# A hybrid SSM and attention block on eight cores: the first chunk of x split first, row swaps by DMA, and a convolution moved ahead

## Chip, cores and metric

The kernel runs on the 8 cores of one Trainium2 chip. Every core runs the same program on its own 128 of the 1,024 tokens, with the tokens before them as context. The metric is the device time in microseconds (us) of the slowest core; lower is better.

## What is computed

One layer: an RMSNorm and one combined projection feed a Mamba-2 scan (with a causal convolution of width 4 on x, B and C) and a sliding-window attention with rotary embedding on the first quarter of each head; both outputs are projected and added to x; then comes an RMSNorm and a gated feed-forward part with a convolution of width 3. All in float32, 1,024 tokens, width 1,024. Cut to the parts that the change touches:

```python
h = rmsnorm(x, norm_mix[i])
proj = h @ w_in[i]
z, xbc, dt_raw, q, k, v = jnp.split(proj, splits, axis=-1)
xbc = jax.nn.silu(causal_dwconv(xbc, conv_w[i], conv_b[i]))
q = partial_rope(rmsnorm(q.reshape(...), q_norm[i]), positions)
k = partial_rope(rmsnorm(k.reshape(...), k_norm[i]), positions)
# partial_rope: rot = [x1*cos - x2*sin, x2*cos + x1*sin, the rest]; x1, x2 are 8 dims of a head each
```

## The kernel before

Everything is kept with channels on the 128 partitions and tokens along the free axis. The order of work is written out by hand for each engine; engines meet at semaphores. SP issues all DMAs, in one queue: small tables (`vec`, `cst`, `wdt`, `pos`), x in four chunks of 256 tokens, and the weights as 114 units of 128x1024 in the order in which TensorE (PE) uses them. A unit goes to one of 8 slots at first, and waits until the unit before it in its slot is used.

**The opening.** `chunk(i)` names the i-th chunk to be loaded. i = 0 is the last 256 tokens of the context, the only ones that q, k, v, C and z need; it lands in `x_first`, and `scale_x` on VectorE (DVE) writes it with the norm's gain to `x_sb`. i = 1, 2, 3 are the first, second and third quarter of the context. For each chunk ScalarE (ACT) squares it (`square_x`, L416), DVE folds the squares (`halve_x`, L739 to L741), PE sums them over partitions with a matrix of ones (`sum_x`, L1187), ACT takes the root (`x_root`, L434) and DVE inverts it (`invert_rms`, L755). Each chunk is also split in a high and a low half of reduced precision, `h_high` on ACT (L427, L429) and `h_low` on DVE (L748, L750), which go to `hT`. `hT`, `x_first` and later tiles share memory. Meanwhile PE multiplies pairs of weight units with the last chunk: `windows(p)`, p = 0 to 6 for k, v, C and four pairs of q (L1157), 16 products each, which the profile counts as 32 instructions; `take(p)` on DVE copies each result out (L767, L774), and `windows(p)` from p = 4 waits for `take(p - 4)`, since there are four banks. `dt_chunk(i)` (L1293) makes one more small projection of each chunk.

**The blocks.** Then PE works through ten blocks b = 0 to 9 of B and x channels: `block_half(b, n)` (L1335), 24 products with 512 columns, for the first 512 tokens (n = 0: chunks i = 1 and 2) and the others (n = 1: chunks i = 3 and 0). Their weights are split into `w_hi` by ACT (`split_hi`, L408) and `w_lo` by DVE (`split_lo`, L725). `take_half` (L897), `conv_begin` on ACT (L470), `convolve` on DVE (L902) and `silu_x` on ACT (L475) make the convolution of a block; `turn_block` (L1346) turns it on PE in the next block. Between the halves stand the small parts of scan and attention. For the rotary embedding PE multiplies k and q with the matrix `pair`, which swaps rows: `k_pairs` (L1210, in b = 1) and `q_pairs` (L1224, in b = 3). `k_finish` (L800) and `q_finish` (L811) on DVE read the swapped rows. In b = 4, 6 and 8 the attention's softmax runs: `scores` on PE, `tops` on DVE, `exps` on ACT, `probs` on DVE (L839 to L841).

After the blocks come z (`late_windows`), the output projection and the feed-forward part. The DMAs for those begin when all blocks are done, because their slots lie in the memory of `hT`.

Of the kernel before, what the change touches and what calls it, by code (L numbers as in the profile page):

```python
# [15 lines left out]
F32 = mybir.dt.float32  # L16
# [101 lines left out]
for _name, _w in (("ident", P), ("ones", P), ("upto", P), ("after", P), ("pair", P), ("half", 2), ("cap6", NE), ("cap7", NE), ("fold", SSM_H)):  # L118
    CST[_name] = slice(_n, _n + _w)
    _n += _w  # L120
# [55 lines left out]
def build():  # L176
# [53 lines left out]
    x_sb, aT, probT, turns, ksq, k_wide, cconv, rest, qraw, turned, qsq = (  # L230
        late[n] for n in ("x_sb", "aT", "probT", "turns", "ksq", "k_wide", "cconv", "rest", "qraw", "turned", "qsq"))
# [39 lines left out]
    ident, ones, upto, after, pair, half, fold = (cst[:, CST[n]] for n in ("ident", "ones", "upto", "after", "pair", "half", "fold"))  # L271
# [31 lines left out]
    pair_ps = [pu[:, 0, 0:8 * QPAD], pa[:, 2, :], pa[:, 3, :]]  # L303
# [51 lines left out]

    with ctx, nc.Block() as block:

        @block.sync
        def _(sp):
# [14 lines left out]

            sp.dma_start(vec[:, 0:NK], vec_d[:, 0:NK]).then_inc(gain_in, 16)
# [9 lines left out]
            unit(5)  # L385
            x_chunk(2)
            sp.dma_start(wdt[:, :, :], wdt_d).then_inc(wdt_in, 16)
            sp.dma_start(cst[:, :], cst_d).then_inc(cst_in, 16)
            unit(6)
            unit(7)  # L390
            for u in range(EARLY_SLOTS, NU):
                if u == EARLY_SLOTS + 2:
                    x_chunk(3)
                unit(u)
# [7 lines left out]
        def _(act):  # L402
# [147 lines left out]
            for b in range(2 + NK):  # L550
# [90 lines left out]
        def _(pool):  # L641
# [38 lines left out]
            for b in range(2 + NK):  # L680
# [17 lines left out]
                if b == 0:  # L698
                    pool.wait_ge(k_ms_done, 1)
# [19 lines left out]
        def _(dve):  # L719
# [954 lines left out]
```

## Time and profile before

| what | value |
|---|---|
| median of 3 runs | 384.26 us (383.66 to 398.88) |
| the profiled execution | 384.35 us |
| its span on the slowest core (core 7) | 381.9 us |
| spans of the eight cores | 379.0 to 381.9 us |
| mean granted clock | 1.000 on die 0, 0.996 on die 1 |
| PE busy | 359.8 us, 94% of the span |
| DVE, ACT, POOL busy | 67%, 50%, 12% of the span |

The span runs from the first to the last instruction of a core; 2.4 us of the time lie around it. An engine's line in a timeline gives start, duration and what ended the idle time ahead of it, in brackets. "PEclk" is the granted clock of TensorE, 1.00 being 2.4 GHz. A float32 product appears as two instructions on PE.

### The profile page before, as it was taken

How to read it: one execution, taken by the hardware profiler on the slowest of the kernel's cores; microseconds unless marked ns; L12 is line 12 of the kernel's file. 1: busy time of each engine (PE TensorE's matmuls, PEld its weight loads, DVE VectorE, ACT ScalarE, POOL GpSimd, SP SyncE). 2: the span in 40 equal slices, each digit the busy share in tenths (PEclk: the TensorE clock that was granted, in tenths of full speed). 3: DMA queues.
4: the chain of work that ended last, by engine and by line, in shares of the span. 5: the costliest groups of instructions: out<-in, count | busy, mean ns of one | idle time of the engine just before them, and what ended most of it. 6: DMA issues, size and time to landing. Idle time of an engine off the chain costs nothing.

```text
span 381.9 us, 7075 instructions; the slowest of 8 cores (379.0 to 381.9 us)
## 1 busy us (share of the span) xinstructions
PE 359.8 (94%) x2294; PEld 309.6 (81%) x2294; DVE 255.3 (67%) x456; ACT 190.3 (50%) x325; POOL 46.7 (12%) x57
## 2 busy tenths in 40 slices
PE   0999979999999999998999999999999999999995
PEld 0897778878778887886888799999888788889983
DVE  1679893678865775558646773226658788778775
ACT  2165850243434446264527442526656676667652
POOL 1000004600022521202301211201200000000000
PEclk9999989999999999999999999999999999999999
DMA  6999974010110101100110399999898999999101
GB/s 161 283 325 329 336 257 166 0 57 0 55 57 0 57 0 57 56 3 6 50 56 0 120 295 327 336 320 331 268 305 284 302 305 335 322 333 333 69 0 56
DMA packets 18323, 66.36 MB, mean 174 GB/s; under 512 B 2160, under 2 KB 2544, under 8 KB 17904
## 3 DMA queue, kind: packets, MB, share of 16 engines
q1 hardware_dynamic: 18288, 65.91, 53.5%
q8 instruction: 19, 0.31, 0.3%
q14 instruction: 16, 0.13, 0.1%
HBM read 65.38 MB, written 0.52 MB: 173 GB/s over the span
## 4 chain that ended last, share of the span: by engine, by line
PE 60%; DVE 13%; ACT 10%; issue 8%; DMA 7%; DVEq 0%; SPq 0%; ACTq 0%; POOLq 0%
PE ps_proj L1335 19%; PE ps_proj L1157 19%; PE ps_proj L1442 7%; DMA x_sb<-x 5%; PE ps_attn L1468 5%; DVE conv L902 4%; ACT w_hi L408 3%; PE ps_turn L1360 2%; DMA raw<-w 2%; DVE w_lo L725 2%; PE ps_turn L1346 2%; ACT prob L453 2%; PE ps_proj L1255 1%; PE ps_proj L1278 1%; DVE hT L748 1%
## 5 line engine op out<-in xcount | busy, mean ns | idle before, releaser
L1335 PE MATMUL ps_proj<-hT,w_hi 128*128 128x512 f32 x320 | 79.9, 402 | 0.0
L725 DVE TENSOR_TENSOR w_lo<-raw,w_hi 128x1024 fp32r<-128x1024 f32 x54 | 65.9, 1220 | 7.6 <-ACT w_hi L408 4.8
L1335 PEld LDWEIGHTS ps_proj<-hT,w_hi 128*128 128x128 f32 x320 | 58.8, 188 | 14.1 <-issue 1.1
L408 ACT ACTIVATE w_hi<-raw 128x1024 fp32r<-128x1024 f32 x54 | 56.5, 1045 | 2.6 <-DMA raw<-w 2.4
L1157 PE MATMUL ps_proj<-x_sb,raw 128*128 128x136 f32 (+2 forms) x224 | 37.7, 332 | 12.8 <-DMA raw<-w 9.9
L1157 PEld LDWEIGHTS ps_proj<-x_sb,raw 128*128 128x128 f32 x224 | 34.3, 207 | 16.8 <-issue 14.5
L902 DVE SCALAR_TENSOR_TENSOR conv<-pre,vec_sb,conv 128x1024 f32<-128x1024 f32 x30 | 43.7, 1455 | 4.6 <-ACT conv L470 2.1
L1157 PEld LDWEIGHTS ps_proj<-h,raw 128*128 128x128 f32 x352 | 42.6, 190 | 1.9 <-issue 0.2
L1157 PE MATMUL ps_proj<-h,raw 128*128 128x130 f32 x352 | 43.1, 275 | 0.0
L1335 PE MATMUL ps_proj<-hT,w_lo 128*128 128x512 f32 x160 | 40.7, 396 | 0.0
L1335 PEld LDWEIGHTS ps_proj<-hT,w_lo 128*128 128x128 f32 x160 | 30.1, 188 | 7.3
L1468 PE MATMUL ps_attn<-w_hi,hid 128*128 128x512 f32 x88 | 28.4, 405 | 1.7 <-DVE w_lo L725 1.7
L897 DVE TENSOR_TENSOR pre<-ps_proj,rs_x 128x512 f32<-128x512 f32 x20 | 13.6, 686 | 22.3 <-PE ps_proj L1335 21.9
L1442 PE MATMUL ps_proj<-w_hi,h2s 128*128 128x512 f32 (+1 forms) x96 | 25.5, 390 | 0.5 <-ACT w_hi L408 0.5
L470 ACT ACTIVATE conv<-pre,vec_sb 128x1024 f32<-128x1024 f32 x10 | 12.4, 1242 | 22.2 <-DVE pre L897 16.7
L982 DVE SCALAR_TENSOR_TENSOR cv<-gate,vec_sb,cv 128x128 f32<-128x128 f32 x44 | 15.5, 352 | 11.6 <-ACT cv L499 8.7
L475 ACT ACT_TABLE_LOAD x9 | 11.5, 1283 | 22.4 <-DVE conv L902 22.4
L1468 PEld LDWEIGHTS ps_attn<-w_hi,hid 128*128 128x128 f32 x88 | 15.7, 188 | 5.8 <-issue 2.9
L499 ACT ACTIVATE cv<-gate,vec_sb 128x128 f32<-128x128 f32 x22 | 10.8, 491 | 18.3 <-DVE gate L976 18.3
L1442 PEld LDWEIGHTS ps_proj<-w_hi,h2s 128*128 128x128 f32 x96 | 15.9, 188 | 2.9 <-issue 0.6
L665 POOL TENSOR_TENSOR Ce<-Ce,CT 128x260 f32<-128x260 f32 x8 | 8.0, 1003 | 67.8 <-ACT Ce L484 67.8
L1157 PE MATMUL ps_proj<-zy,raw 128*128 128x130 f32 x128 | 15.2, 276 | 0.0
(232 smaller groups left out, 542.1 us busy)
## 6 DMA issues: line engine op xcount, KB each, us to landing
raw<-w SPq DMA_DIRECT2D x114, 512.0 KB, 8.9
x_sb<-x SPq DMA_DIRECT2D x3, 1024.0 KB, 19.8
x_first<-x SPq DMA_DIRECT2D x2, 512.0 KB, 7.3
x_own<-x_ext SPq DMA_DIRECT2D x1, 520.0 KB, 5.6
out<-o SPq DMA_DIRECT2D x2, 256.0 KB, 2.1
cst_sb<-cst SPq DMA_DIRECT2D x1, 459.0 KB, 20.6
vec_sb<-vec SPq DMA_DIRECT2D x1, 145.0 KB, 9.8
S<-pos SPq DMA_DIRECT2D x1, 128.0 KB, 10.9
```

The lines of the kernel that those rows point to most:

```text
L408: nc.scalar.activation(w_hi[buf(n)][:, :], raw[slot(SPLIT[n])][:, :], ACT.Copy).then_inc(w_hi_done, 1)
L470: nc.scalar.activation(conv[b % 2][:, :], pre[:, SSM_CONV - 1:], ACT.Identity, bias=one("conv_b", b), scale=tap(b, SSM_CONV - 1)).then_inc ...
L475: nc.scalar.activation(conv[b % 2][:, :], conv[b % 2][:, :], ACT.Silu).then_inc(silu, 1)
L499: nc.scalar.activation(cv[f % 2][:, :], gate_sb[f % 2][:, HALO:], ACT.Identity, bias=one("ffn_b", f), scale=one("ffn_w", f * FFN_CONV + 2) ...
L725: nc.vector.tensor_tensor(w_lo[buf(n)][:, :], raw[slot(SPLIT[n])][:, :], w_hi[buf(n)][:, :].bitcast(F32), ALU.subtract).then_inc(w_lo_done, 1)
L897: nc.vector.tensor_tensor(pre[:, SSM_CONV - 1 + cols.start:SSM_CONV - 1 + cols.stop], pa[:, n, :], rs_x[:, cols], ALU.mult).then_inc(pre_d ...
L902: ins = nc.vector.scalar_tensor_tensor(conv[b % 2][:, :], pre[:, j:j + L], tap(b, j), conv[b % 2][:, :], ALU.mult, ALU.add)
L982: ins = nc.vector.scalar_tensor_tensor(cv[f % 2][:, :], gate_sb[f % 2][:, j:j + OWN], one("ffn_w", f * FFN_CONV + j), cv[f % 2][:, :], ALU ...
L1157: ins = mm(ps, raw[s][:, k * P:(k + 1) * P], tokens(k), start=k == 0, stop=k == NK - 1)
L1335: ins = mm(pa[:, n, :], weights[wt][:, k * P:(k + 1) * P], hT[:, k, part_, n * 512:(n + 1) * 512], start=k == 0 and wt == "hi" and part_ = ...
L1442: ins = mm(pa[:, 2 + g % 2, 0:width], h2s[:, k, part_, :], w[:, j * width:(j + 1) * width], start=i == 0 and wt == "hi" and part_ == 0 and ...
L1468: ins = mm(pu[:, o_, :], hid[f % DOWN_LAG][:, tok], w[buf(n_)][:, o_ * 512:(o_ + 1) * 512], start=f == 0 and n == 0, stop=last and n == 2)
```

## The change

In the opening, chunk i = 0 is split first: `h_high(0)` and `h_low(0)` stand right behind `square_x(0)` and `halve_x(0)`. `block_half(0, 0)` waits for the low halves of chunks 0 to 2 alone (h_lo at 6), `block_half(0, 1)` for all (h_lo at 8); before, one wait for all stood ahead of the blocks. `qraw` moves to the memory of the first dead chunk, so that `take(3)` waits for chunks 0 and 1 alone (`first_chunk_dead`). On PE, 19 products of ones with 512 columns stand ahead of `windows(0)`; `windows(6)` moves ahead of the last `dt_chunk` and `sum_x`. On SP, `wdt` comes ahead of chunk 2, chunk 3 two units later, and `cst` behind the first block's unit.

```diff
+            pe.wait_ge(ones_set, 1)
+            for _ in range(19):
+                mm(pa[:, 3, :], ones_r[:, :], over(ones_r[:, :], 4), start=True, stop=True)
             windows(0)
...
-            pe.wait_ge(h_lo, 2 * NCHUNK)
...
                     pe.wait_ge(taken, 5 + n)
+                    pe.wait_ge(h_lo, (6, 8)[n])
```

The matrix `pair` and its products are gone. Two tiles `kswap` and `qswap` are zeroed on POOL, and eight DMAs of 8 rows each copy the swapped rows out of `kraw` and `qraw`; the sign sits in the frequency table. DVE reads these tiles in place of PSUM.

```diff
+            def swap_halves(dst, src, landed):
+                for head in (0, HD):
+                    for to, at in ((head, head + RH), (head + RH, head)):
+                        sp.dma_start(dst[to:to + RH], src[at:at + RH]).then_inc(landed, 16)
...
+                if u == UNIT["z", 0]:
+                    sp.wait_ge(swaps_clear, 2)
+                    sp.wait_ge(taken, 1)
+                    swap_halves(kswap, kraw, k_swapped)
+                    sp.wait_ge(taken, NPAIR)
+                    swap_halves(qswap, qraw, q_swapped)
...
-            def k_pairs():
-                pe.wait_ge(v_done, 1)
-                mm(pu[:, 1, :], pair, flat(kraw[:, :, :]), start=True, stop=True).then_inc(k_perm, 1)
...
-                mm(pair_ps[a], pair, qraw[:, part_cols(a)], start=True, stop=True).then_inc(q_perm, 1)
...
+                    x_dead(pool)
+                    nc.gpsimd.memset(kswap[:, :, :], 0.0).then_inc(swaps_clear, 1)
+                    wait_used(pool, UNIT["q", 7])
+                    nc.gpsimd.memset(qswap[:, :], 0.0).then_inc(swaps_clear, 1)
...
                 dve.wait_ge(turned_x, g + 1)
                 dve.wait_ge(k_cos, 1)
+                dve.wait_ge(k_swapped, 64)
```

In b = 4, 6 and 8, `conv_begin` stands ahead of `exps` on ACT, and `convolve` ahead of `probs` on DVE.

```diff
+                conv_begin(b)
                 if b in (4, 6, 8):
                     exps((b - 4) // 2)
-                conv_begin(b)
...
                 if b in (4, 6, 8):
+                    convolve(b)
                     probs((b - 4) // 2)
```

PE's opening before, from its first instruction to the first half of block 0 (L1157 is `windows`, L1187 `sum_x`, L1293 `dt_chunk`, L1335 `block_half`):

```order
L1157 MATMUL ps_proj<-x_sb,raw 128x134 x16
L1187 MATMUL ps_attn<-conv,ones_r 128x256
L1293 MATMUL ps_turn<-x_sb,wdt 32x256 x8
L1157 MATMUL ps_proj<-x_sb,raw 128x136 x16
L1293 MATMUL ps_turn<-x_sb,CT 32x256 x8
L1157 MATMUL ps_proj<-x_sb,raw 128x136 x16
L1187 MATMUL ps_attn<-zy,ones_r 128x256
L1293 MATMUL ps_turn<-x_sb,CT 32x256 x8
L1157 MATMUL ps_proj<-x_sb,raw 128x136 x16
L1187 MATMUL ps_attn<-conv,ones_r 128x256
L1293 MATMUL ps_turn<-x_sb,CT 32x256 x8
L1157 MATMUL ps_proj<-x_sb,raw 128x136 x16
```

The same place now (L1182 is `windows`, L1212 `sum_x`, L1310 `dt_chunk`, L1353 `block_half`):

```order
L1493 MATMUL ps_proj<-ones_r 128x512 x19
L1182 MATMUL ps_proj<-x_sb,raw 128x256 x16
L1212 MATMUL ps_attn<-zy,ones_r 128x256
L1182 MATMUL ps_proj<-x_sb,raw 128x256 x16
L1182 MATMUL ps_proj<-x_sb,raw 128x134 x16
L1212 MATMUL ps_attn<-conv,ones_r 128x256
L1310 MATMUL ps_turn<-x_sb,wdt 32x256 x8
L1310 MATMUL ps_turn<-x_sb,CT 32x256 x16
L1182 MATMUL ps_proj<-x_sb,raw 128x136 x16
L1212 MATMUL ps_attn<-zy,ones_r 128x256
L1182 MATMUL ps_proj<-x_sb,raw 128x136 x48
L1310 MATMUL ps_turn<-x_sb,CT 32x256 x8
```

The products of ones are new; three `windows` now run without a part between them, and the last `dt_chunk` stands behind all of them.

SP's queue from chunk 1 on, before (L370 is a weight unit, L373 a chunk of x):

```order
L373 DMA x_sb<-x 128x2048
L370 DMA raw<-w 128x1024 x2
L373 DMA x_sb<-x 128x2048
L387 DMA wdt<-w_dt 128x256
L388 DMA cst_sb<-cst 128x918
L370 DMA raw<-w 128x1024 x4
L373 DMA x_sb<-x 128x2048
```

The same stretch now, to the swaps (L377 is a weight unit, L380 a chunk of x, L385 a row swap):

```order
L377 DMA raw<-w 128x1024 x2
L398 DMA wdt<-w_dt 128x256
L380 DMA x_sb<-x 128x2048
L377 DMA raw<-w 128x1024 x6
L380 DMA x_sb<-x 128x2048
L377 DMA raw<-w 128x1024 x3
L406 DMA cst_sb<-cst 128x790
L377 DMA raw<-w 128x1024 x9
L385 DMA kswap<-bt 8x512 x4
L385 DMA qswap<-qraw 8x1088 x4
```

Six weight units stand ahead of the last chunk of x where four and `cst` stood; the swaps come when 24 units are issued, ahead of z's.

DVE in b = 6, before (L897 is `take_half`, L933 and L941 the scan's decay weights, L902 `convolve`, L725 `split_lo`):

```order
L922 TENSOR_TENSOR xall<-ps_turn,wx 128x1024
L933 SCALAR_TENSOR_TENSOR W<-ps_attn,nacs,cst_sb 128x130 x4
L839 TENSOR_TENSOR inv<-row_sum,sink_exp 128x8
L840 RECIPROCAL inv<-inv 128x8
L841 TENSOR_TENSOR prob<-prob,inv 128x1024
L941 TENSOR_TENSOR W<-W,cb 128x520
L902 SCALAR_TENSOR_TENSOR conv<-pre,vec_sb,conv 128x1024 x3
L725 TENSOR_TENSOR w_lo<-raw,w_hi 128x1024
```

DVE in b = 6 now (L923 is `convolve`, L860 to L862 `probs`):

```order
L945 TENSOR_TENSOR xall<-ps_turn,wx 128x1024
L956 SCALAR_TENSOR_TENSOR W<-ps_attn,nacs,cst_sb 128x130 x4
L923 SCALAR_TENSOR_TENSOR conv<-pre,vec_sb,conv 128x1024 x3
L860 TENSOR_TENSOR inv<-row_sum,sink_exp 128x8
L861 RECIPROCAL inv<-inv 128x8
L862 TENSOR_TENSOR prob<-prob,inv 128x1024
L964 TENSOR_TENSOR W<-W,cb 128x520
L748 TENSOR_TENSOR w_lo<-raw,w_hi 128x1024
```

The three steps of the convolution stand ahead of the softmax's division and of the decay weights.

## Rows read from the trace of the kernel before

**Rows 1.** Chain of work that ended last: start us, us, what (instructions).

```profile
9.26 9.46 PE ps_proj L1157 x32
...
50.25 5.61 PE ps_proj L1157 x32
55.87 5.62 PE ps_proj L1335 x24
...
69.69 5.72 PE ps_proj L1335 x24
...
81.67 0.86 PE ps_attn L1210 x2
...
83.43 0.43 DVE bt L911
...
105.90 0.41 PE ps_attn L1224 x2
106.31 1.89 PE ps_proj L1224 x4
```

**Rows 2.** PE by stretches: from:to and length, busy (instructions), clock, DMA share, GB/s.

```profile
9.20:14.20 5.00, 4.94 (x12) 1.00 0.96 260
14.20:18.60 4.40, 4.40 (x22) 1.00 1.02 307
...
51.20:54.60 3.40, 3.40 (x18) 0.54 0.67 229
...
55.80:219.30 163.50, 160.33 (x896) 1.00 0.13 43
219.30:353.70 134.40, 132.71 (x959) 1.00 0.97 314
```

**Rows 3.** Timeline of PE: start us, us, line, operation, out<-in, shape, count [idle before].

```profile
18.98 10.72 PE L1157 MATMUL ps_proj<-x_sb,raw 128*128 128x256 f32 x64
...
31.72 3.94 PE L1157 MATMUL ps_proj<-x_sb,raw 128*128 128x136 f32 x32 [0.59 <-DMA raw<-w]
```

**Rows 4.** What PE waited for over the span: us in total, times, longest us.

```profile
PE ps_proj L1157 <- DVE bt L774: 2.9, 1, 2.9
PE ps_turn L1346 <- ACT conv L475: 2.4, 2, 1.7
...
PE ps_attn L1224 <- DVE acsT L884: 0.4, 1, 0.4
```

**Rows 5.** Timeline of DVE, the opening and b = 6.

```profile
1.34 0.35 DVE L1005 CAST ones_r<-unit 128x128 fp32r<-128x128 f32 x1
...
11.18 1.14 DVE L733 TENSOR_SCALAR x_sb<-x_first,vec_sb 128x256 f32<-128x256 f32 x4 [2.40 <-DMA x_first<-x]
...
44.13 3.25 DVE L748 SCALAR_TENSOR_TENSOR hT<-x_sb,vec_sb,hT 128x256 fp32r<-128x256 f32 x8
...
171.02 0.17 DVE L839 TENSOR_TENSOR inv<-row_sum,sink_exp 128x8 f32<-128x8 f32 x1 [2.73 <-ACT sink_exp L454]
```

**Rows 6.** Timeline of ACT in the opening.

```profile
28.09 2.01 ACT L416 ACTIVATE zy<-x_sb 128x1024 f32<-128x1024 f32 x2 [0.29 <-DMA x_sb<-x]
...
39.55 2.01 ACT L416 ACTIVATE conv<-x_sb 128x1024 f32<-128x1024 f32 x2 [5.90 <-DMA x_sb<-x]
41.47 3.29 ACT L427 ACTIVATE hT<-x_sb,vec_sb 128x256 fp32r<-128x256 f32 x8
...
48.18 1.06 ACT L408 ACTIVATE w_hi<-raw 128x1024 fp32r<-128x1024 f32 x1 [0.21 <-DMA raw<-w]
```

**Rows 7.** Timeline of POOL, its first instruction after the opening's memsets.

```profile
62.70 1.67 POOL L645 TENSOR_TENSOR k_rs<-k_ms,power 128x8 f32<-128x8 f32 x1 [60.33 <-DVE k_ms L1056]
```

**Rows 8.** DMA issues: out<-in, queue, count, KB each, median us from issue to landing.

```profile
raw<-w SPq DMA_DIRECT2D x114, 512.0 KB, 8.9
x_sb<-x SPq DMA_DIRECT2D x3, 1024.0 KB, 19.8
...
cst_sb<-cst SPq DMA_DIRECT2D x1, 459.0 KB, 20.6
```

More of the change, by code:

```diff
@@ L117 @@
 CST, _n = {}, 0
-for _name, _w in (("ident", P), ("ones", P), ("upto", P), ("after", P), ("pair", P), ("half", 2), ("cap6", NE), ("cap7", NE), ("fold", SSM_H)):
+for _name, _w in (("ident", P), ("ones", P), ("upto", P), ("after", P), ("half", 2), ("cap6", NE), ("cap7", NE), ("fold", SSM_H)):
     CST[_name] = slice(_n, _n + _w)
@@ L268, in build @@
     pa, pt, pu = psum("ps_proj", 4), psum("ps_turn", 2), psum("ps_attn", 2)
-    ident, ones, upto, after, pair, half, fold = (cst[:, CST[n]] for n in ("ident", "ones", "upto", "after", "pair", "half", "fold"))
+    ident, ones, upto, after, half, fold = (cst[:, CST[n]] for n in ("ident", "ones", "upto", "after", "half", "fold"))
     caps = [cst[:, CST["cap6"]], cst[:, CST["cap7"]]]
@@ L385, in _ @@
             unit(5)
+            sp.dma_start(wdt[:, :, :], wdt_d).then_inc(wdt_in, 16)
             x_chunk(2)
-            sp.dma_start(wdt[:, :, :], wdt_d).then_inc(wdt_in, 16)
-            sp.dma_start(cst[:, :], cst_d).then_inc(cst_in, 16)
             unit(6)
@@ L1007, in _ @@
             halve_x(0)
+            h_low(0)
             dve.wait_ge(vec_in, 16)
@@ L1081, in _ @@
                     mix_weights(b - 3)
-                if b < 1 + NK:
+                if b < 1 + NK and b not in (4, 6, 8):
                     convolve(b)
@@ L1478, in _ @@
             dt_chunk(0)
+            dt_chunk(1)
+            dt_chunk(2)
             windows(3)
-            dt_chunk(1)
+            sum_x(2)
             windows(4)
-            sum_x(2)
-            dt_chunk(2)
             windows(5)
+            windows(6)
+            dt_chunk(3)
             sum_x(3)
-            dt_chunk(3)
-            for p in range(6, NPAIR):
-                windows(p)
-            pe.wait_ge(h_lo, 2 * NCHUNK)
             for b in range(2 + NK):
@@ L1503, in _ @@
                     state(b - 4)
-                if b == 3:
-                    for a in range(3):
-                        q_pairs(a)
                 if b in (4, 6, 8):
@@ L1580, in constants @@
     cst[:, CST["after"]] = r[:, None] > r[None, :]
-    d = r % HD
-    first, second = r[d < RH], r[(d >= RH) & (d < ROPE)]
-    cst[first + RH, CST["pair"].start + first] = -1.0
-    cst[second - RH, CST["pair"].start + second] = 1.0
     cst[r, CST["half"].start + r // HD] = 1.0
@@ L1647 @@
     inv_freq = np.float32(THETA) ** (-np.arange(0, ROPE, 2, dtype=np.float32) / np.float32(ROPE))
-    vec[:, VEC["inv_freq"].start] = np.where(d < ROPE, inv_freq[d % RH], 0)
+    vec[:, VEC["inv_freq"].start] = np.where(d < RH, -inv_freq[d % RH], np.where(d < ROPE, inv_freq[d % RH], 0))
     s, r = arr(sinks)[0], np.arange(P)
```

92 lines of the change are left out of this document (47 added, 45 removed).

## The prediction

> **What bounds the kernel now.** I read three views in this order. The chain of waits first: it is PE nearly throughout, with a piece of DMA and DVE in the opening. Then PE's busy time by stretches: from 55.8 to 219.3 us, the ten blocks, PE is busy 160.33 of 163.50 us at full clock; from 219.3 to 353.7 us 132.71 of 134.40 [rows 2]. So in the blocks time goes only if PE's work goes or its 3.2 us of waiting, and what PE saves ahead of 219.3 us moves all that follows, since the weights of the last part are requested when the blocks end and move along. Last, the opening, where PE is not the only bound: it starts at 9.26 us and the blocks at 55.87 us [rows 1], 46.6 us later, and four things in it are not work at full pace:
>
> - `windows(0)` takes 9.46 us [rows 1]. From 9.2 to 14.2 us PE has 12 instructions in 5.0 us (0.42 us each), from 14.2 on 22 in 4.4 us (0.20 each) [rows 2]. The clock's column reads 1.00 in both, but the pace is that of half a clock (1.2 for 2.4 GHz), after PE had done nothing at all.
> - a wait of 0.59 us for a unit ahead of `windows(3)` [rows 3].
> - a wait of 2.9 us ahead of `windows(6)`, ended by DVE's `take(2)` [rows 4], which stands behind the low halves of chunks 3 and 0.
> - `windows(6)` itself: 5.61 us [rows 1] where the same shape took 3.94 [rows 3]. After that idle time the granted clock is 0.54 from 51.2 to 54.6 us [rows 2], mostly the 1.2 GHz level.
>
> **The opening, step by step.** *`windows(0)`.* At full pace it takes what `windows(1)` takes: 10.72 us for `windows(1)` and `(2)` less 3.94 for the narrower one, 6.8 us [rows 3]. That saves 2.7 us if the products of ones have brought the clock up when the first unit lands, still at 9.26. But the second half of the first chunk lands at 11.18 us and DVE scales it slice by slice, four in 1.14 us [rows 5]: the fifth product can start at 11.5, at full pace it is wanted at 9.26 + 4 x 0.42 = 10.95. So 0.5 us comes back as a wait: 2.1 us saved. Do the ones themselves delay it? They can start when `ones_r` is set, at 1.69 us [rows 5]. A product with 512 columns takes 5.62 / 24 = 0.234 us at full clock [rows 1]: 19 take 4.4 us at best and 8.9 at half clock, ending at 6.1 or 10.6. If the clock rises after about 4.9 us of work, as in `windows(0)` before [rows 2], 10.5 of them run slowly and the rest fast: 1.7 + 4.9 + 2.0 = 8.6 us, ahead of 9.26. I take this: no delay.
>
> The Trainium skill, "TensorE: Matmul & The Clock Gate", Part 1, says that the array is throttled by default and that activity releases it, but also that the moment varies from run to run and that one should not fit a count of cold products. By this the term may come out anywhere from 0 to 2.1 us, and the time up to 2.1 us above mine. The trace has one such rise, so no run here shows the spread.
>
> *The waits.* `windows(3)` now has two `dt_chunk` ahead of it, and its units have landed by then: 0.6 us saved. `take(1)` and `take(2)` come ahead of `h_low(2)`, so `windows(6)` finds its bank free: 2.9 us saved, and without that idle time the clock stays up: 5.61 - 3.94 = 1.7 us. Together 2.1 + 0.6 + 2.9 + 1.7 = **7.3 us**, and PE would be ready for block 0 at 48.6 us.
>
> *Is block 0 ready too?* The last chunk lands later now. Between chunk 2 (28.09) and chunk 3 (39.55 us) [rows 6] came `wdt`, `cst`, four units and the chunk: 128 + 459 + 2,048 + 1,024 = 3,659 KB [rows 8] (`wdt` is 128x256 floats) in 11.46 us, 319 KB per us. Now `wdt` comes first (0.4 us), then six units and the chunk, 4,096 KB: 28.09 + 0.4 + 12.8 = 41.3 us. Then ACT squares (2.01), makes the high half (3.29) and splits block 0's weights (1.06) [rows 6]: 47.7 us, 0.9 ahead of PE. The first half needs neither the low half of chunk 3 nor `w_lo` before its 17th product, at 48.6 + 3.7 = 52.3: DVE, 3.25 us for that low half [rows 5] from about 46.9, then one `split_lo`, is there at about 51.3. So the old wait for all low halves, which was never late by itself, does no harm either. `cst`, two units behind the chunk, is there at 47.5 by the same pace; its first reader is `k_sums`, after the first half.
>
> **The row swaps.** PE loses 0.86 us (`k_pairs`) and 0.41 + 1.89 us (`q_pairs`) [rows 1]: **3.2 us**, all on a full engine. `q_pairs` also waited 0.4 us for DVE's decay sums [rows 4]; the next reader of these sums is `scores`, half a block later or more, so up to 0.4 is saved, but the decay products hang on the same sums through POOL: I take **0.2**. DVE's reads move from PSUM to SBUF; the trace has no such read of this shape, and DVE is not last there (`block_half(3, 1)` starts behind `q_pairs`, not behind DVE), so I put 0.
>
> What is added lies off PE. Two memsets on POOL stand ahead of its wait for `k_ms`, which ended at 62.70 us after 60.33 idle [rows 7]: POOL has nothing else to do. Without that cover they would delay `k_rs`, read only in b = 2. The eight DMAs stand in SP's queue behind unit 23, whose slot comes free when `split_lo(1)` is done, about 55 us. Behind them wait only z's units, not used before the blocks end. The wait that can bite is `read_b(0)` on DVE in b = 1 (83.43 before [rows 1], now about 75.3), with the convolutions of all later blocks behind it. No transfer of 8 rows is in the trace; bounds are nothing and the 20.6 us that `cst` took, itself behind a long queue [rows 8]. At 55 the queue is nearly empty (in the block stretch DMA moved 43 GB/s [rows 2]), so it is nearer the low end, some 62 us; at the high end the landing is at 57 + 20.6 = 78, 2.5 us late.
>
> **The order of the convolution.** PE waits 2.4 us in two `turn_block` for ACT's SiLU [rows 4], in b = 7 and 9, whose convolution in b = 6 and 8 stood behind a softmax for which DVE waited 2.73 us [rows 5]. Now the convolution fills this wait, three steps of about 1.3 us, and is ready 5 us earlier. What is late next is the decay weights (L941), moved behind it by under a microsecond and wanted by `scan_out` some 3 us later. **2.4 us**.
>
> **Sum.** 7.3 + 3.2 + 0.2 + 2.4 = 13.1 us. The profiled execution took 384.35 us (span 381.9), the median of the runs is 384.26: **384.35 - 13.1 = 371.3 us**, span 368.8, 3.4% faster.
>
> **Rivals.**
> - *The clock does not rise in time.* For it: the clock's column shows nothing of the first rise. Ones at half clock to 10.6 us and `windows(0)` as slow as before: 1.3 + 2.1 = 3.4 us lost, 374.7 us. Chance 0.13.
> - *The last chunk lands later still.* SP waits for a used slot ahead of units 8 to 11, all ahead of the chunk. Against it: chunk 3 took 19.8 us from issue to landing [rows 8], so the queue was full. Beyond 0.9 us each microsecond counts; 3 us late gives 373.4. Chance 0.12.
> - *DVE becomes the bound in b = 1 to 3*, where the chain ran through it at 83.43 [rows 1]: what the swaps free turns into waits, 3.4 us lost, 374.7. Against it: what DVE does there waits on PE too and moves with it. Chance 0.08.
> - *Slower: the swaps land late.* DVE stands at `read_b(0)` until all four of k's are there, and PE soon after. From landing at 75.3 us each microsecond costs one; at 88.4 the gain is used up, and past 96 (13.1 + 2% of 384) the kernel is slower by over 2%. The longest landing above gives 373.8, so only a queue that serves small rows far worse than anything in the trace gets there. Chance 0.03, half of it slower by over 2%.
>
> **How the numbers follow.** My forecast has 0.64; its own range is 369.5 to 373. Any one rival but the last stays under 375; two together come to 378. Gains that I left out (0.2 at the decay sums, 0.5 at the first chunk, and pieces of PE's remaining waits) could add 2 to 3 us. The range of 8 in 10 is 368.5 to 376.5. 2% is about what a measurement of this kernel can tell from no change; that is 376.6 us: faster by over 2% has 0.85 (the forecast, each single rival and part of their pairs), within 2% 0.13, slower 0.02.
>
> **What would show it.** `windows(0)` at about 7.3 us from 9.3; no wait over 1 us on PE ahead of block 0 and no fall of the clock near 50; block 0 from 48.6 and block 1 from 62.4 (69.69 before); no PE product on `pair`; no DVE wait on a DMA at `read_b`; `turn_block` without a wait in b = 7 and 9; the first z window at 206.2 (219.3 before). Block 0 past 50, or an idle PE in b = 1 to 3, would prove me wrong.

## The result: 2.5% faster, about 3 us short of the forecast, nearly all of it lost in block 2

The ratio of the changed kernel's time to the time before is **0.9747 [0.972, 0.9774]**; the profiled execution took 373.92 us for 384.35. (The plain medians, 382.8 and 391.5 us, hold executions in which some cores ran at a lower clock; the ratio leaves those out, and the table of the experiments leaves out two such cores of `b1_pool_late`.) The forecast was 371.3 us; the sum took off 13.1 us and the profiled execution shows 10.4.

I go through the span with four marks on PE's timeline of the slowest core, 7 before and 3 after: the start of block 0, the start of the first z window, and both ends of the span. (The chain of waits gives the same marks up to 0.35 us later.)

| stretch, us | before | after | difference | the sum said |
|---|---|---|---|---|
| to block 0 | 55.62 | 48.59 | -7.03 | -7.3 |
| block 0 to first z window | 163.63 | 160.82 | -2.81 | -5.8 |
| first z window to the end | 162.65 | 161.99 | -0.66 | 0 |
| span | 381.9 | 371.4 | -10.5 | -13.1 |

These are the slowest cores. As a mean over all eight, block 0 starts at 54.24 us before and at 48.11 after, 6.1 earlier: before, the clock fell near 50 us on cores 5, 6 and 7 alone, so the sum's 1.7 us for `windows(6)` was there to be saved on the slowest core and not on most.

The opening came out nearly as worked out. PE's timeline of the kernel after (start us, us, line, operation, out<-in, shape, count, idle before), which answers to [rows 3]:

```profile
9.63 1.97 PE L1182 MATMUL ps_proj<-x_sb,raw 128*128 128x256 f32 x8 [1.21 <-DMA raw<-w]
12.22 5.42 PE L1182 MATMUL ps_proj<-x_sb,raw 128*128 128x256 f32 x24 [0.62 <-DVE x_sb L756]
...
17.91 10.72 PE L1182 MATMUL ps_proj<-x_sb,raw 128*128 128x256 f32 x64
...
31.72 3.97 PE L1182 MATMUL ps_proj<-x_sb,raw 128*128 128x136 f32 x32
...
36.03 11.28 PE L1182 MATMUL ps_proj<-x_sb,raw 128*128 128x136 f32 x96
...
48.59 1.75 PE L1353 MATMUL ps_proj<-hT,w_hi 128*128 128x512 f32 x6
```

`windows(0)` takes 8.0 us with its wait instead of 9.46; `windows(4)` to `(6)` are one piece at full pace, 3.76 us each. The wait of 2.9 us and the low clock behind it are gone. ACT starts to square the last chunk at 41.73 us (forecast 41.3).

What the blocks lose stands in PE's waits from 48 to 210 us (in total, times, longest us), which answer to [rows 4]:

```profile
PE ps_proj L1326 <- DVE dA L894: 1.8, 1, 1.8
PE ps_proj L1295 <- ACT probT L478: 0.5, 2, 0.3
```

The waits for ACT's SiLU and for DVE's decay sums of [rows 4] are gone. New is one wait of 1.8 us in b = 2 for dA, the decay exponents; before, that wait took 0.3. And the half block behind it is slow on some cores. PE by stretches (from:to, length, busy, clock, DMA share, GB/s), core 3 and, with much the same wait (1.91 us), core 5:

```profile
83.70:85.40 1.70, 1.66 (x12) 0.80 0.00 0
85.40:87.40 2.00, 2.00 (x6) 0.50 0.00 0
```

```profile
83.70:85.40 1.70, 1.70 (x14) 1.00 0.00 0
85.40:87.40 2.00, 2.00 (x10) 1.00 0.00 0
```

Behind the wait the granted clock fell to 0.50, the 1.2 GHz level, on cores 1, 2, 3 and 6 and stayed at 1.00 on the other four. The stretch from block 0 to the first z window shows the price core by core: 159.4 to 159.6 us where the clock stayed up, 160.8 to 160.9 where it fell. Of the 3.0 us that the blocks lack, this wait makes 1.5 (1.84 for 0.34 before) and the clock 1.3.

In the time of this one execution the clock's part does not show, because of something else at the end. Core 0 kept its clock, did its blocks in 159.5 us, and yet has the same span of 371.4 us as core 3. SP's wait for the last stores, cores 0 and 3:

```profile
SPq L418 <- DMA out<-o: 3.2, 1, 3.2
```

```profile
SPq L418 <- DMA out<-o: 1.7, 1, 1.7
```

This wait is 1.7 to 2.2 us on most cores and 3.1 to 3.7 on others. Over all profiles of this document it was long on 23 of 80 cores where the kernel has the products of ones at the start (ten profiles), and on none of 32 where it has not (before, and a1, c1 and e1 of the next section). On cores 0 and 7 here a 16 KB transfer on the DMA queue for instructions moves beside these stores; on the other six it comes later. Why the ones should bring it there was not tested. So the whole time can hide a gain of 1 to 1.5 us, and the stretches show more.

The chain of waits (start us, us, what) shows what is late. It leaves PE at 61 us, for the first time in the blocks, and comes back only with dA at 83.74:

```profile
54.55 0.79 PE ps_attn L1230 x8
55.33 5.73 PE ps_proj L1353 x24
61.16 0.70 DVE pre L918
61.95 1.25 ACT conv L489
63.29 1.31 DVE conv L923
64.69 2.14 DVE conv L923
...
70.59 1.21 DVE w_lo L748
71.80 0.60 DVE pre L918
72.77 0.37 DVE cconv L841
...
76.21 1.28 ACT L585
78.34 0.32 ACT dt L589
80.21 0.96 DVE dt L887
83.74 0.43 PE ps_proj L1326 x2
...
85.57 6.92 PE ps_proj L1353 x24
```

Read it backwards: dA needs dt's exponential from ACT; ACT loads that table (L585) behind the SiLU of C, which needs DVE's convolution of C (L841); that stands in DVE's queue behind the convolution of block 0 (L923). DVE's and POOL's timelines show what holds DVE up:

```profile
63.29 6.04 DVE L923 SCALAR_TENSOR_TENSOR conv<-pre,vec_sb,conv 128x1024 f32<-128x1024 f32 x3 [1.44 <-ACT conv L489]
...
69.64 1.02 DVE L877 SCALAR_TENSOR_TENSOR dt<-dt 128x128 f32<-128x128 f32 x1
...
78.02 0.23 DVE L881 TENSOR_SCALAR dt<-dt 128x128 f32<-128x128 f32 x1 [0.88 <-ACT dt L587]
...
83.40 4.05 DVE L923 SCALAR_TENSOR_TENSOR conv<-pre,vec_sb,conv 128x1024 f32<-128x1024 f32 x3
```

```profile
58.31 1.67 POOL L664 TENSOR_TENSOR k_rs<-k_ms,power 128x8 f32<-128x8 f32 x1 [6.63 <-DVE k_ms L1080]
...
63.91 1.83 POOL L707 TENSOR_TENSOR kT<-bt,turns 128x512 f32<-128x512 f32 x1
65.70 4.82 POOL L673 TENSOR_TENSOR qT<-qraw,rest 128x64 f32<-128x64 f32 x3
```

The same lines of the kernel before (DVE's convolution of block 0 and its copy of B's turned tile, POOL's products of q; core 7):

```profile
70.23 5.56 DVE L902 SCALAR_TENSOR_TENSOR conv<-pre,vec_sb,conv 128x1024 f32<-128x1024 f32 x3 [1.44 <-ACT conv L470]
...
83.43 0.96 DVE L911 COPY bt<-ps_turn 128x768 f32<-128x768 f32 x1 [0.96 <-PE ps_turn L1346]
```

```profile
69.52 3.80 POOL L654 TENSOR_TENSOR qT<-qraw,rest 128x64 f32<-128x64 f32 x3
```

The same convolution takes 4.05 us in b = 1 and 6.04 in b = 0, where POOL makes the cosine products of k and q beside it. The two met before as well (5.56 us), but less: now the convolution takes 0.48 us more, and a short step behind it (dt's absolute value, L877) 1.02 for 0.29, together 1.2. And before, DVE still waited for PE ahead of that copy (0.96 us); now it waits for ACT's exponential (0.88 us). It reaches dt's add 29.4 us behind block 0, for 28.7 before: 0.7 of the 1.5 us. The rest is PE, which has no `k_pairs` (0.86 us) ahead of dA any more. POOL begins all this when DVE hands it `k_ms`: at 58.31 us, 4.39 earlier than before [rows 7], while PE is 7.03 us earlier. PE has the sums for `k_ms` done at 55.34 (54.55 + 0.79 in the chain); DVE comes to them 2.7 us later, still busy with what the opening left.

### The profile page after: what moved, and what is told of

It is laid out like the page before. It is cut to its first block, busy times and chain, and to the rows that moved or that the text cites. A ratio compares the mean times of both kernels' runs of the same rounds, so it can differ in the third digit from the quotient of the medians.

```text
span 371.4 us, 7113 instructions; the slowest of 8 cores (369.7 to 371.4 us)
## 1 busy us (share of the span) xinstructions
PE 359.6 (97%) x2305; PEld 311.3 (84%) x2305; DVE 256.4 (69%) x456; ACT 191.5 (52%) x325; POOL 50.9 (14%) x59
## 4 chain that ended last, share of the span: by engine, by line
PE 76%; DVE 7%; ACT 7%; issue 6%; DMA 2%; DVEq 0%; SPq 0%; ACTq 0%; POOLq 0%
PE ps_proj L1353 26%; PE ps_proj L1182 23%; PE ps_proj L1460 7%; PE ps_attn L1486 5%; ACT w_hi L427 3%; PE ps_turn L1378 3%; DMA x_first<-x 2%; DVE w_lo L748 2%; PE ps_turn L1364 2%; PE ps_attn L1402 1%; PE ps_proj L1272 1%; PE ps_turn L1310 1%; DVE conv L923 1%; PE ps_proj L1295 1%; PE ps_attn L1404 1%
## 5 line engine op out<-in xcount | busy, mean ns | idle before, releaser
L1353 PE MATMUL ps_proj<-hT,w_hi 128*128 128x512 f32 x320 | 80.9, 405 | 0.0
L1353 PEld LDWEIGHTS ps_proj<-hT,w_hi 128*128 128x128 f32 x320 | 59.8, 192 | 13.9 <-issue 0.6
L923 DVE SCALAR_TENSOR_TENSOR conv<-pre,vec_sb,conv 128x1024 f32<-128x1024 f32 x30 | 42.5, 1418 | 4.0 <-ACT conv L489 1.9
L1182 PEld LDWEIGHTS ps_proj<-h,raw 128*128 128x128 f32 x352 | 42.6, 190 | 1.9 <-issue 0.2
L1182 PE MATMUL ps_proj<-h,raw 128*128 128x130 f32 x352 | 43.1, 275 | 0.0
L1353 PE MATMUL ps_proj<-hT,w_lo 128*128 128x512 f32 x160 | 40.7, 396 | 0.0
L1353 PEld LDWEIGHTS ps_proj<-hT,w_lo 128*128 128x128 f32 x160 | 30.1, 188 | 7.3
L1182 PE MATMUL ps_proj<-x_sb,raw 128*128 128x136 f32 (+2 forms) x224 | 33.4, 308 | 1.8 <-DMA raw<-w 1.2
L1182 PEld LDWEIGHTS ps_proj<-x_sb,raw 128*128 128x128 f32 x224 | 30.8, 190 | 4.7 <-issue 3.0
L918 DVE TENSOR_TENSOR pre<-ps_proj,rs_x 128x512 f32<-128x512 f32 x20 | 13.7, 687 | 21.9 <-PE ps_proj L1353 21.7
L684 POOL TENSOR_TENSOR Ce<-Ce,CT 128x260 f32<-128x260 f32 x8 | 9.2, 1153 | 72.7 <-ACT Ce L503 72.7
L494 ACT ACT_TABLE_LOAD x9 | 11.5, 1283 | 10.6 <-DVE conv L923 10.5
L1182 PE MATMUL ps_proj<-zy,raw 128*128 128x130 f32 x128 | 15.2, 276 | 0.0
```

What stands on the lines that cost most here:

```text
L494: nc.scalar.activation(conv[b % 2][:, :], conv[b % 2][:, :], ACT.Silu).then_inc(silu, 1)
L918: nc.vector.tensor_tensor(pre[:, SSM_CONV - 1 + cols.start:SSM_CONV - 1 + cols.stop], pa[:, n, :], rs_x[:, cols], ALU.mult).then_inc(pre_d ...
L923: ins = nc.vector.scalar_tensor_tensor(conv[b % 2][:, :], pre[:, j:j + L], tap(b, j), conv[b % 2][:, :], ALU.mult, ALU.add)
L1182: ins = mm(ps, raw[s][:, k * P:(k + 1) * P], tokens(k), start=k == 0, stop=k == NK - 1)
L1353: ins = mm(pa[:, n, :], weights[wt][:, k * P:(k + 1) * P], hT[:, k, part_, n * 512:(n + 1) * 512], start=k == 0 and wt == "hi" and part_ = ...
```

## The experiments

Twelve runs in four groups, each with the kernel before on the same chip. "Blocks" is the stretch from block 0 to the first z window on PE's timeline; it is the same within 0.4 us on the cores of a kernel whose clock stays up there, so it shows tenths that the whole time does not.

| kernel | ratio, 95% | wait for dA | blocks, clock up | blocks, clock fell (cores) |
|---|---|---|---|---|
| before | 1 | 0.3 | 163.6 to 163.7 | |
| changed | 0.9747 [0.972, 0.9774] | 1.7 to 2.0 | 159.5 | 160.8 (1, 2, 3, 6) |
| a1_no_ones | 0.9756 [0.9723, 0.9789] | 1.0 to 2.0 | 158.8 to 158.9 | 160 to 164 (6 cores) |
| a2_old_conv | 0.9822 [0.9794, 0.985] | 2.0 to 2.1 | 161.8 | 163 to 165 (1, 2, 3, 5, 7) |
| a3_pairs_back | 0.9812 [0.977, 0.9853] | 1.0 to 1.3 | 162.2 to 162.5 | 165.3 (1) |
| c1_old_opening | 0.983 [0.9806, 0.9854] | 0.8 to 0.9 | 158.3 | 159.9 (1) |
| a4_ones_in_wait | 0.9716 [0.9694, 0.9739] | 0.2 to 0.5 | 159.5 | none |
| b1_pool_late | 0.9777 [0.9725, 0.9828] | 0.8 (six cores) | 160.4 | 163.5 (3) |
| b2_pool_act | 0.9694 [0.9654, 0.9734] | 0.8 | 159.1 | none |
| d1_act_only | 0.97 [0.9675, 0.9725] | 0.8 to 0.9 | 158.2 to 158.3 | none |
| d2_pool_early | 0.9678 [0.9653, 0.9704] | 0.8 | 158.4 | 160.0 (7) |
| d3_all | 0.964 [0.9616, 0.9663] | none | 157.2 | none |
| e1_d3_no_ones | 0.9662 [0.9647, 0.9677] | none | 157.2 | none |

### One part undone at a time

**The ones.** The loop of 19 products is taken out:

```diff
-            pe.wait_ge(ones_set, 1)
-            for _ in range(19):
-                mm(pa[:, 3, :], ones_r[:, :], over(ones_r[:, :], 4), start=True, stop=True)
```

> The changed kernel without the 19 products of ones. My sum gives them 2.1 us: the first windows at 9.4 to 9.6 us in place of 8.0 (first product to last, with its two waits), the blocks from 50.5 to 51 in place of 48.9 us, and the time at 376 to 376.5 where the changed kernel takes 374.3. The rival that nothing hangs on them, since the last chunk of x lands at 41.7 us whatever PE does, gives blocks from 49 to 49.5 us and 374.3 to 374.8.

Block 0 starts at 49.09 us as a mean over the cores, for 48.11 with the ones: 1.0 us, not 2.1. That is where the rival had it (49 to 49.5), but its reason is not what the trace shows: PE waits for nothing between `windows(0)` and block 0, and `windows(0)` does get slower, 8.8 to 9.9 us. On core 5, in one piece:

```profile
8.28 9.53 PE L1182 MATMUL ps_proj<-x_sb,raw 128*128 128x256 f32 x32 [8.28 <-DMA raw<-w]
```

With the ones, the two pieces of `windows(0)` take 1.97 + 5.42 = 7.4 us on the slowest core, where I had 6.8, and between them PE has caught up with the second half of the first chunk, which then sets the end: the last 24 products start at 12.22 us, where I had 11.5. The whole time does not show the 1.0 us (0.9756 for 0.9747, with intervals wider than that). Two things work against it: without the ones the wait for dA is shorter on four cores (1.0 to 1.3 us), and none of the eight cores has a long wait for the last stores.

**The convolution's order.** `exps` again ahead of `conv_begin` on ACT, `probs` without the convolution ahead of it on DVE:

```diff
-                conv_begin(b)
                 if b in (4, 6, 8):
                     exps((b - 4) // 2)
+                conv_begin(b)
...
                 if b in (4, 6, 8):
-                    convolve(b)
                     probs((b - 4) // 2)
```

> The changed kernel with the old order of exps and convolution in b = 4, 6 and 8. By my sum the two waits of turn_block come back, 1.7 and 0.8 us in b = 7 and 9, and the time is 2.4 us longer: 376.7. If the gain there was given back at the probT waits that the changed kernel shows (0.5 us), the loss is 1.9 us: 376.2. Under 1 us would say that the order does not matter.

The ratio goes up by 0.0075, 2.9 us of 384; the blocks by 2.3 us where the clock stays up. PE's waits on core 0 show the old ones again:

```profile
PE ps_turn L1363 <- ACT conv L494: 2.4, 2, 1.7
PE ps_proj L1325 <- DVE dA L894: 2.0, 1, 2.0
```

The term of 2.4 us holds.

**The row swaps.** `pair` and its products on PE are back, without the DMAs and the memsets:

```diff
+                if b == 1:
+                    k_pairs()
+                if b == 3:
+                    for a in range(3):
+                        q_pairs(a)
...
-                    swap_halves(kswap, kraw, k_swapped)
-                    swap_halves(qswap, qraw, q_swapped)
```

> The changed kernel with the two products on the matrix pair in place of the DMA swaps. My sum: 3.4 us longer, 377.7. The theory that I hold now, that the 0.86 us of k_pairs only turned into a wait for dA in b = 2 (1.84 us in place of 0.34) and that this wait lets the clock fall on four of eight cores (1.3 us more in the next half block): k_pairs costs nothing, the clock does not fall, and only q_pairs counts, 2.3 + 0.4 - 1.3: about 1.4 us longer, 375.7, with a wait for dA of 0.9 us or less.

0.0065 more, 2.5 us; the sum had 3.4, and I had expected 1.4 here, with the clock's 1.3 us given back. The clock does stay up on seven cores, but the blocks take 2.7 to 3.0 us more on them. The wait for dA is 1.0 to 1.3 us here, for 1.7 to 2.0 without `k_pairs`: its 0.86 us of [rows 1] were next to no gain, since PE stood before dA for some 0.7 us longer. The terms of `q_pairs` (2.3 + 0.2) are most of what is left.

**The opening.** The changed kernel with the orders of the opening before, on PE, ACT, DVE and SP, without the ones; swaps and convolution order stay. PE's part of the edit, cut:

```diff
...
-            windows(4)
-            windows(5)
-            windows(6)
-            dt_chunk(3)
-            sum_x(3)
...
+            windows(5)
+            sum_x(3)
+            dt_chunk(3)
+            for p in range(6, NPAIR):
+                windows(p)
+            pe.wait_ge(h_lo, 2 * NCHUNK)
```

> The changed kernel with the opening of before: the old order of chunks, products and DMAs, no ones, one wait for all low halves. By my sum the opening is worth 7.3 us: 381.6 us, with blocks from 54 to 56 us. My theory of dA says more: in the old order POOL's products start earlier against the blocks, so that PE waits only about 0.6 us for dA and the clock does not fall, 2.5 us of the loss comes back, and the time is about 379. If the wait for dA is 1.2 us or more here, the removal of k_pairs makes it (0.34 + 0.86), not the opening.

Block 0 starts at 54.74 us, 6.6 later than in the changed kernel, but the whole is only 0.0083, 3.2 us, slower. The blocks tell much of why: they take 158.3 us, 5.3 less than before, nearly the 5.8 of the sum. So swaps and order do give what was worked out, and it is the new opening that costs the blocks 1.2 us (2.5 where the clock falls). That leaves 4.1 to 5.4 us for the 3.2 of the ratios; the intervals of the two ratios and the last stores are wide enough for the rest, but no run shows it. DVE's and POOL's timelines on core 3:

```profile
69.33 5.57 DVE L922 SCALAR_TENSOR_TENSOR conv<-pre,vec_sb,conv 128x1024 f32<-128x1024 f32 x3 [1.44 <-ACT conv L488]
...
82.99 0.22 DVE L880 TENSOR_SCALAR dt<-dt 128x128 f32<-128x128 f32 x1
```

```profile
68.62 3.80 POOL L672 TENSOR_TENSOR qT<-qraw,rest 128x64 f32<-128x64 f32 x3
```

From the start of block 0 the convolution begins at the same time in both (14.6 and 14.7 us behind it), but q's products end 17.7 us behind it here and 21.9 in the changed kernel. DVE reaches dt's add 28.3 us behind block 0 without waiting for ACT; in the changed kernel 29.4 us, 0.88 of it waiting. These 1.2 us are the difference of the blocks, and they are the 0.47 us of the convolution and the 0.73 of the short step behind it.

### The wait filled

Seven products of ones stand ahead of `sum_decays(0)`, where PE waits for dA:

```diff
                 if b == 2:
+                    for _ in range(7):
+                        mm(pa[:, 3, :], ones_r[:, :], over(ones_r[:, :], 4), start=True, stop=True)
                     sum_decays(0)
```

> The changed kernel with 7 products of ones (7 x 0.234 = 1.64 us) into an unused bank ahead of sum_decays(0) in b = 2, where PE waits 1.84 us. If the idle time is what lets the clock fall, the granted clock stays at 1.00 on all cores near 85 us, the next half block takes 5.7 us on all cores, and the time is 1.0 to 1.5 us shorter: 372.8 to 373.3. If the clock falls for another reason, it falls as before and the time stays at 374.3.

The blocks take 159.5 us on seven cores (159.8 on core 6), what the changed kernel takes where its clock stays up; behind dA it falls on none. The ratio is 0.003 lower, 1.2 us, but the intervals overlap, so the time alone would not show it. The cores do: the fall costs the blocks 1.3 us, and with the wait filled it comes on none of eight, for four of eight in either profile without. So it hangs on PE doing nothing in that wait.

### Who makes dA late

**The changed kernel again**, beside the next two:

> The changed kernel itself, as the measure for the three beside it: 0.975 of the kernel before, about 374.5 us, with PE waiting 1.7 to 2.0 us for dA on every core and the clock falling after it on some cores.

0.9743 [0.9713, 0.9773], and the clock falls on cores 0, 1, 6 and 7: not the same four as before.

**POOL held back.** q's cosine products wait until dA is ready:

```diff
                 if b == 2:
+                    pool.wait_ge(dA_ready, 1)
                     for a in range(3):
                         q_cosine(a)
```

> The changed kernel with POOL's rotary products of q held back until dA is ready. My theory: dA is late because these products (4.82 us on POOL) run beside the first convolution on DVE, which takes 6.04 us in place of 5.56, and one short step after it 1.02 in place of 0.29. Then the convolution takes 4.1 to 5.2 us, the short step 0.29, PE waits 0.4 to 0.9 us for dA, the clock does not fall, and the time is 1.5 to 2.5 us shorter than the changed kernel's. The rival, that PE merely arrives earlier and DVE and ACT set dA by themselves: the wait stays at 1.5 us or more and the time as it is.

The wait for dA falls to 0.8 us as it should, but the ratio is no better. The products now run beside the next convolution, which takes 6.02 us instead of 4.05, and two new waits come behind it, for the SiLU of that convolution and for an exponential of ACT behind it (PE's waits, core 1):

```profile
PE ps_turn L1365 <- ACT conv L494: 1.2, 1, 1.2
PE ps_proj L1327 <- DVE dA L895: 0.8, 1, 0.8
PE ps_proj L1333 <- ACT dt L598: 0.6, 1, 0.6
```

**POOL held back, and ACT's order.** Also, ACT makes exp and ln of dt ahead of the SiLU of C, so that the table is loaded before C's convolution is done:

```diff
+                    nc.scalar.activation(ea[:, :], vec[:, VEC["a_log"]], ACT.Exp)
+                    act.wait_ge(dt_abs, 1)
...
                     act.wait_ge(c_conv, 1)
                     nc.scalar.activation(CT[:, :, :], cconv[:, :, :], ACT.Silu).then_inc(c_silu, 1)
-                    nc.scalar.activation(ea[:, :], vec[:, VEC["a_log"]], ACT.Exp)
-                    act.wait_ge(dt_abs, 1)
```

> As the run with POOL's products held back, and ACT makes the exponential and the logarithm of dt ahead of the SiLU of C (DVE waits 0.88 us for that exponential in the changed kernel). Theory: the wait for dA goes to 0.3 us or less, and the time is 0.5 to 1 us below that run, 2 to 3 us below the changed kernel. If DVE itself sets dA then, nothing more comes of it.

0.9694: the wait of 1.2 us is gone (ACT needs no table load ahead of that SiLU any more), that of 0.6 is still there, and the clock stays up on all cores. But the wait for dA stays at 0.8 us, where I expected 0.3 or less: with POOL away and ACT's order changed, something else sets it.

**ACT's order alone**, POOL as in the changed kernel; the edit is the second half of the one above.

> The changed kernel, but ACT makes exp and ln of dt ahead of the SiLU of C; POOL is as in the changed kernel. Stretch from the start of block 0 to the first z window on PE, per core: 159.5 us in the changed kernel where the clock stays up in b=2, 160.85 where it falls, 163.6 before, 158.34 with the opening of before. Theory 1 (POOL's cosine products slow DVE's first convolution, and what DVE is late by reaches dA in full): the convolution stays near 6.0 us, dA comes no earlier, PE still waits 1.8 us, the stretch 159.5 or 160.85 as before, time 374 us. Theory 2 (ACT's place for exp and ln is the bottleneck of dA, the slow convolution only adds to it): the 0.88 us that DVE waits for ACT is saved, PE waits about 1.0 us, the stretch is 158.7 us without a fall of the clock, time 372.6 to 373.5 us.

The convolution is as slow as ever, and yet the wait for dA is 0.8 to 0.9 us and the blocks take 158.3 us. DVE's timeline, core 3:

```profile
62.60 6.10 DVE L923 SCALAR_TENSOR_TENSOR conv<-pre,vec_sb,conv 128x1024 f32<-128x1024 f32 x3 [1.44 <-ACT conv L489]
...
75.39 0.96 DVE L933 COPY bt<-ps_turn 128x768 f32<-128x768 f32 x1 [0.48 <-issue]
76.26 0.22 DVE L881 TENSOR_SCALAR dt<-dt 128x128 f32<-128x128 f32 x1
76.99 0.23 DVE L883 TENSOR_SCALAR dt<-dt 128x128 f32<-128x128 f32 x1 [0.51 <-ACT dt L587]
```

On this core DVE is idle for 0.48 us ahead of the copy of tile 0 (75.39), so there it has caught up with whatever its convolution lost; on the other seven it goes on without idle time, and PE's wait for dA is at most 0.1 us longer. So theory 1 of this run falls: the lost time does not reach dA through DVE's queue, but through ACT, whose SiLU, table load and exp hung on the end of C's convolution.

**POOL earlier.** The cosine products come ahead of POOL's wait for `k_ms`, `k_rs` behind them:

```diff
                     nc.gpsimd.tensor_tensor(kT[:, :, :], kraw[:, :, :], over(k_wave[:, 1, :], 2), ALU.mult).then_inc(k_cos, 1)
-                if b == 2:
                     for a in range(3):
                         q_cosine(a)
+                    pool.wait_ge(k_ms_done, 1)
+                    inverse_root(k_rs[:, :], k_ms[:, :], 8)
...
```

> The changed kernel, but POOL makes its waves, k's cosine product and q's ahead of its wait for k_ms, so they run from about 53 to 61.5 us instead of 58.3 to 70.5, ahead of DVE's first convolution, and k_rs comes behind them. Theory 1 (the collision of POOL's products with DVE's first convolution is what made dA late): the convolution takes 4.05 us instead of 6.04, dt's abs 0.29 instead of 1.02, PE's wait for dA falls from 1.84 to the 0.8 to 0.9 us that stand there with the opening of before, the clock stays up, and the stretch from block 0 to the first z window is 158.34 us on all cores; time about 372.3 us. Theory 2 (DVE's queue out of the opening is what is late, whoever runs beside it): the wait stays at 1.8 us and the time at 374 us.

As theory 1 says, to the tenth: the convolution takes 4.07 us, q's products 2.81, dA is waited for 0.78 us, the blocks take 158.4, and behind dA the clock stays up on all cores. DVE's and POOL's timelines, core 3:

```profile
61.88 4.07 DVE L922 SCALAR_TENSOR_TENSOR conv<-pre,vec_sb,conv 128x1024 f32<-128x1024 f32 x3 [1.44 <-ACT conv L489]
```

```profile
56.66 2.81 POOL L673 TENSOR_TENSOR qT<-qraw,rest 128x64 f32<-128x64 f32 x3
59.43 1.67 POOL L664 TENSOR_TENSOR k_rs<-k_ms,power 128x8 f32<-128x8 f32 x1
```

So the 1.0 us by which dA was later than 0.8 needs both, the collision and ACT's order; either one mended takes all of it away, to 0.1 us. What is left of 0.8 us must have another cause, since it also stood in b2, where ACT's order was changed and the convolution took 4.91 us; my theory is the round trip to ACT for ln.

**All of it.** Both edits, and DVE adds one to the exponential right behind C's convolution:

```diff
                 if b == 1:
                     c_convolve()
+                    dve.wait_ge(dt_exp, 1)
+                    nc.vector.tensor_scalar(t3[:, :, :], t2[:, :, :], 1.0, None, ALU.add).then_inc(dt_one, 1)
```

> As d2_pool_early, and ACT makes exp and ln of dt ahead of the SiLU of C, and DVE adds one to the exponential right behind the convolution of C instead of behind its copy of tile 0, so that ln is there when the chain to dA starts. Theory: of the remaining wait of 0.8 us for dA, 0.73 us (0.22 + 0.51 us on DVE) goes and PE waits 0.1 us or less; the stretch from block 0 to the first z window is 157.6 us, the clock stays up, time about 371.5 us, which is what was predicted for the change. Rival: what DVE does meanwhile (the add, 0.3 us) delays its reads of PE's banks, the wait moves there, and the time stays at 372.3 us or above.

No wait for dA on any core, blocks of 157.2 us, 370.76 us: faster than both kernels, and near what was predicted for the change. The add is the one edit here that neither b2 nor d1 nor d2 had, and 0.8 us stood in all three; both edits without the add were not run. PE's only waits from 48 to 210 us:

```profile
PE ps_proj L1294 <- ACT probT L478: 0.5, 2, 0.3
```

### The ones once more

`d3_all` without the loop of ones, so that nothing in block 2 can take the gain back:

> d3_all without the 19 products of ones at the start: what the ones are worth where nothing behind the opening takes it back. Theory (the second half of the first chunk bounds windows(0) with the ones, so they save less than the 2.1 us of the sum): windows(0) takes 9.2 to 9.6 us instead of 7.5 to 8.4 with its waits, block 0 starts about 1.1 us later, the stretch from block 0 to the first z window stays at 157.2 us, time about 371.9 us. Rival (the sum's 2.1 us): block 0 starts 2.1 us later, time 372.9 us. Rival (the ones give nothing, since DMA bounds the opening anyway): 370.8 us.

Block 0 starts at 49.05 us for 47.94, 1.1 later, and the blocks take 157.2 us in both: the ones are worth 1.1 us at block 0. The ratios, 0.9662 [0.9647, 0.9677] and 0.964 [0.9616, 0.9663], differ by 0.8 us, with intervals that overlap, and the plain medians by 0.2 us (370.95 and 370.76). So what of the 1.1 us reaches the time is not shown; with the ones two cores wait long for their last stores (3.2 and 3.7 us), without them none (1.7 to 1.8).

## Why the prediction was right and wrong

- **Right: the verdict and the opening.** Block 0 was forecast for 48.6 on the chain and stands at 48.94, block 1 for 62.4 and stands at 62.59; the wait of 2.9 us, the one of 0.59 and the low clock are gone, and the last chunk came within 0.5 us of what was worked out. That the whole opening is right to 0.3 us is partly luck: the ones came out at 1.0 to 1.1 us instead of 2.1, and 0.6 of the difference is made up by `windows(4)` to `(6)`, which take 3.76 us each in one piece where the sum left them at 3.94 to 3.98. (The sum for `cst` at 47.5 us is that for three units ahead of it, which is right, and not for two.)
- **Right: the swaps' DMAs and the convolution's order.** DVE does not wait for a DMA at `read_b`: it goes there from one step to the next without idle time, and between 62.3 and 71 us the DMA queues carry nothing on any core, where the estimate had the swaps landed at some 62. `turn_block` no longer waits, and a2 gives 2.3 to 2.9 us for the 2.4.
- **Wrong: the step that nothing in b = 1 to 3 would eat the gain.** An idle PE in b = 1 to 3 was named as what would prove me wrong, and PE is idle for 1.8 us in b = 2. I gave the rival "DVE becomes the bound in b = 1 to 3" 0.08 because "what DVE does there waits on PE too and moves with it". Before, DVE did wait for PE there (0.96 us ahead of the copy); but not all that it does moves with PE. POOL's products start when DVE hands over `k_ms`, and that moved 2.6 us less than PE. So more of them fell on DVE's convolution, and through ACT's order dA came late. The rival's price was 3.4 us and the blocks lack 3.0, but that is no hit: 1.3 of the 3.0 is the clock, and the rest came through ACT, and not through DVE as the bound.
- **Wrong: `k_pairs` as a full gain.** I called PE a full engine there, but did not ask how early dA could be. It was waited for 0.34 us already, so most of what PE saved ahead of it (0.86 us) went into that wait (some 0.7 in a3).
- **Left out: the clock.** I counted the fall behind the opening's wait, which the change removed, and not that a new wait brings its own; it cost the blocks 1.3 us on four cores, the slowest among them. In this execution a core without the fall ended as late, for its last stores.

Part by part for the slowest core: opening 7.0 (7.3), blocks 2.8 (5.8), last part 0.7 (0). With the blocks mended the same opening gives 370.76 us, 0.5 under the forecast: the blocks then take 157.2 us, 0.6 less than the sum had, 0.3 of it because the kernel before waited that long for dA and now nothing does.

## What to carry to other kernels

When PE is full and is let through earlier, ask of each engine that feeds it what sets that engine's start: whatever hangs on another chain (here DVE's backlog to POOL, DVE to ACT's table load) does not move along, and the first product that reads its result shows by how much. A chain that crosses engines has its slack at its narrowest place: here dt's exponential stood behind an unrelated SiLU and its table, and two lines moved on ACT, the table load with them, gave back what the collision had taken. And price a wait on PE with what the clock does behind it.

## What the runs showed of the hardware

- **The clock after a short wait.** Behind waits of 1.7 to 2.1 us the granted clock fell to 0.50 on four of eight cores in either profile of the changed kernel, on different ones, and the length does not tell which (fell after 1.82, stayed after 1.91). Behind 0.77 to 0.93 us (c1, d1, d2: 24 cores) it fell on none. Between these it fell on two of twelve cores (1.11 us in a1, 1.26 in a3; the others waited 0.98 to 1.26). A fall cost the blocks 1.3 us on most cores; on core 7 of b0 the clock stayed down longer, and the blocks took 162.4 us, 2.9 more. It can also come without a wait: on core 7 of d2 PE was busy throughout, with 24 products of one or two columns ahead of the fall (timeline, then stretches):

```profile
104.18 1.85 PE L1248 MATMUL ps_attn<-cst_sb,qsq 128*128 128x2 f32 x16
105.95 0.24 PE L1252 MATMUL ps_attn<-cst_sb,qsq 128*32 128x1 f32 x8
106.13 5.55 PE L1352 MATMUL ps_proj<-hT,w_hi 128*128 128x512 f32 x16
```

```profile
106.00:108.00 2.00, 2.00 (x16) 0.91 0.00 0
108.00:110.00 2.00, 2.00 (x6) 0.50 0.00 0
```

  The other seven cores ran the same products and kept their clock. The same place is where it fell on cores 3 and 5 of a1, core 1 of a3 and core 1 of c1. What decides between the cores stays open.
- **DVE beside POOL.** DVE's convolution of 4.05 us took 6.04 beside POOL's products, and these took 1.83 + 4.82 us for 1.29 + 2.81 away from it (d2). The Trainium skill, "SBUF — State Buffer", section "SBUF: two separate sides", says that DVE and GpSimd share one pair of ports as an exclusive lock: a DVE instruction with two inputs in SBUF and a GpSimd instruction that reads SBUF compete for it, and the one that comes second waits for the other's whole instruction. The trace agrees in that instructions of both engines, with such inputs, take longer; apart they come to 8.15 us, together they were done in 7.23 (63.29 to 70.52), so some of the work did overlap.
- **The ones** took between 5.9 and 7.5 us over the cores and runs for the same 19 products. In the profiled execution of the changed kernel PE then waited for the first unit on five cores (0.3 to 1.6 us); on the other three the first products followed straight on.
